# Neighbourhood attention by pairs of heads: scores on the two row halves of TensorE, outputs in the two halves of a bank's partitions

## The chip, the cores and the metric

The kernel runs on one core of one Trainium2 chip. The metric is the device time of one execution in microseconds (us); the median over runs is compared. The engines are PE (TensorE), DVE (VectorE), ACT (ScalarE), POOL (GpSimd) and SP, which issues the weight transfers.

## The reference

The kernel computes a block of a model with 256 rows (4 x 64 positions) of 1024 features: a modulated norm, one input projection, a hyena branch and a neighbourhood attention whose outputs are gated and merged, an expert layer with gathered rows, and two further layers. The change touches the attention alone. Cut to what matters:

```python
def neighbourhood_attention(q, k, v, k_ctx, v_ctx, rpb):    # 8 heads of 64 features
    ...
    s_loc = jnp.einsum('brqhd,brikhd->bhrqik', qg, kg).astype(jnp.float32) * scale + bias.astype(jnp.float32)
    s_loc = jnp.where(col_mask[:, None, :], s_loc, NEG_INF).reshape(B, H, rows, GRID_W, wr * GRID_W)
    s_ctx = jnp.einsum('brqhd,bchd->bhrqc', qg, k_ctx).astype(jnp.float32) * scale
    p = jax.nn.softmax(jnp.concatenate([s_loc, s_ctx], axis=-1), axis=-1).astype(v.dtype)
    ...
    out = (jnp.einsum('bhrqik,brikhd->brqhd', p_loc, vg)
           + jnp.einsum('bhrqc,bchd->brqhd', p[..., n_loc:], v_ctx))
```

For 256 rows a head's scores are 256 x 512: 256 columns for the rows of the grid, with a bias and a mask, and 256 for the context.

## The kernel before

The kernel is written in Bass: each engine has its own instruction stream, and semaphores order them. Around the attention each engine's order is written out by hand, with loops over the eight heads, 0 to 7, in each of which it works on two tiles of 128 rows (`t`).

PE (the `@block.tensor` function) does four things in turn: `half_gates(h)`, half of the input projection for one pair of gate banks, which is no part of the attention and fills PE's time; `na_turned(h)`, the transposes of a head's probabilities; `na_scores(h)`; and `na_out(h)`. Its order in the program, for h from 1 to 8, is gate half h, transposes of head h-1, scores of head h+1, outputs of head h-1. The scores of heads 0 and 1 stand ahead of the loop. An fp32 matmul appears as two MATMUL instructions in the trace, so a head's scores are eight (four matmuls with a contraction over 64 rows of the array) and its outputs eight (four matmuls whose 128 columns hold two heads' values, of which half is read). Weights of the gate halves come as chunks of 512 KB through a ring of six places (`wring`), which SP fills in the order of `weight_order`. ACT makes of each chunk a rounded high part (`w_hi`), and POOL the rest (`w_lo`, in two instructions, one for each half of the columns); PE multiplies both. A ring of four holds these parts. One gate half takes two chunks.

DVE, for each head: bias added and maximum taken, for both tiles (L2036, L2342), the next head's bias masked (L2036), the two reciprocals of the sums (L2349), then three dot products of 128 x 1024 with chunks of `w_adaT` that pass through the same ring (L2324, "ada dots"), for every second head a bias added to two gate banks (L2313), and the low part of the previous head's outputs (L2029). ACT, for each head: exponential of both tiles (L1484, with the sum), normalising of both (L1644), high parts of the weight chunks that are due (L1473), the evacuation of the previous head's transposes (L1484), and the high part of that head's outputs (L1480). Where a high part of a chunk stands on ACT is set by `SplitStream`: ahead of the first wait by which the places that it needs are known to be free.

`psum_order` is the one list of PSUM uses; `NA_BANKS` gives the attention's banks: scores 2 to 5, transposes 6 and 7, outputs 6 and 7, gates 0 and 1.

## Time and profile before

| | us |
|---|---|
| median of 3 runs | 2188.31 (2186.16 to 2191.74) |
| the profiled execution's own time | 2188.61 |
| its span | 2186.8 |
| first scores of the attention begin | 196.59 |
| first matmul of the hyena branch's output product | 285.69 |

The span is what the profile covers of one execution; the execution's own time holds 1.8 us more. In the rows a busy PE is one with a matmul in flight; "idle before <-" says how long an engine stood idle ahead of an instruction and what ended that. All times within the span count from its start. PE's clock has two levels, 1.2 and 2.4 GHz; PEclk in the rows is the share of 2.4 that was granted.

### The profile page before, as it was taken

The numbers are of one execution on the slowest core, as the hardware profiler recorded it, in microseconds if no ns is written. First come the engines' busy times: TensorE is split into PE (matmuls) and PEld (weight loads), VectorE is DVE, ScalarE is ACT, GpSimd is POOL, SyncE is SP. The second block draws the span as 40 slices with busy tenths as digits, with TensorE's granted clock in tenths as the row PEclk, the third lists the DMA queues.
The fourth block names the chain that finished last, engine by engine and source line by source line (L and its number), as shares of the span: only waits on it lengthen the run. The fifth ranks groups of instructions, "written<-read, shape, count | busy, mean of one in ns | idle before, by whom it ended". The sixth has DMA issues, their size and how long they took to land.

```text
span 2186.8 us, 26118 instructions
## 1 busy us (share of the span) xinstructions
PE 1954.6 (89%) x8958; PEld 1426.9 (65%) x8958; DVE 1386.8 (63%) x2856; ACT 1038.4 (47%) x1941; POOL 1036.7 (47%) x840
## 2 busy tenths in 40 slices
PE   6999988797777778678999999999999999998998
PEld 2867767643323333233699777778879977787887
DVE  5758864586666676765377653278854775326887
ACT  4424545322122122121546686466664568845665
POOL 1633586664444444433687567700038865781000
PEclk9999999899999999999999999999999999999999
DMA  8423765899999999999555454545545535454553
GB/s 336 148 87 120 262 239 165 323 410 421 422 421 421 422 421 421 422 421 406 195 178 162 133 175 144 183 145 193 193 155 178 177 127 173 146 182 153 193 193 106
DMA packets 111445, 534.27 MB, mean 244 GB/s; under 512 B 12496, under 2 KB 12880, under 8 KB 77904
## 3 DMA queue, kind: packets, MB, share of 16 engines
q1 hardware_dynamic: 67104, 244.72, 34.0%
q0 software_dynamic: 38720, 275.96, 30.8%
q10 hardware_dynamic: 5488, 11.92, 1.7%
q8 instruction: 72, 1.18, 0.2%
q14 instruction: 61, 0.50, 0.1%
HBM read 531.43 MB, written 1.11 MB: 244 GB/s over the span
## 4 chain that ended last, share of the span: by engine, by line
PE 61%; DMA 22%; ACT 7%; DVE 3%; issue 3%; POOL 3%; ACTq 0%; another core or an unknown queue 0%; DVEq 0%; POOLq 0%; SPq 0%
PE psum L877 59%; DMA pair_rows<-in_peer_uv,arena 12%; DMA arena<-in_peer_uv,arena 6%; DMA wring<-in_peer_uv,arena 3%; ACT w_hi L1473 2%; PE psum L956 2%; ACT arena L1484 1%; POOL w_lo L2901 1%; POOL w_lo L2899 1%; ACT arena L1847 1%; DMA cols<-in_cols 0%; ACT a_parts L1480 0%; DVE arena L2847 0%; ACT arena L1855 0%; ACT arena L1718 0%
## 5 line engine op out<-in xcount | busy, mean ns | idle before, releaser
L877 PE MATMUL psum<-w_hi,a_parts 128*128 128x512 f32 (+1 forms) x2112 | 674.8, 395 | 24.3 <-POOL w_lo L2901 12.6
L2899 POOL TENSOR_TENSOR w_lo<-wring,w_hi 128x512 fp32r<-128x512 f32 x280 | 376.5, 1345 | 524.7 <-ACT w_hi L1473 514.0
L1473 ACT ACTIVATE w_hi<-wring 128x1024 fp32r<-128x1024 f32 (+1 forms) x414 | 431.3, 1053 | 284.5 <-PE psum L877 250.2
L877 PE MATMUL psum<-a_parts,w_hi 128*128 128x256 f32 (+1 forms) x1920 | 479.4, 330 | 9.8 <-DVE a_parts L2031 8.7
L877 PEld LDWEIGHTS psum<-w_hi,a_parts 128*128 128x128 f32 x2112 | 397.8, 189 | 121.1 <-POOL w_lo L2901 15.2
L877 PE MATMUL psum<-w_lo,a_parts 128*128 128x512 f32 (+1 forms) x1056 | 410.6, 389 | 0.0
L877 PE MATMUL psum<-arena 128*128 128x512 f32 (+7 forms) x1148 | 330.5, 451 | 79.5 <-ACT arena L1718 49.4
L2901 POOL TENSOR_TENSOR w_lo<-wring,w_hi 128x512 fp32r<-128x512 f32 x280 | 391.1, 1397 | 0.0
L877 PE MATMUL psum<-a_parts,w_lo 128*128 128x256 f32 x1312 | 371.9, 283 | 0.0
L877 PEld LDWEIGHTS psum<-a_parts,w_hi 128*128 128x128 f32 x1920 | 324.3, 192 | 44.8 <-issue 10.1
L877 PEld LDWEIGHTS psum<-arena 128*128 128x128 f32 (+2 forms) x1148 | 183.1, 198 | 209.6 <-issue 118.0
L877 PE MATMUL psum<-pair_rows,arena 128*128 128x512 f32 x512 | 248.8, 635 | 62.3 <-ACT arena L1718 62.3
L877 PEld LDWEIGHTS psum<-a_parts,w_lo 128*128 128x128 f32 x1312 | 252.1, 192 | 0.7
L877 PEld LDWEIGHTS psum<-pair_rows,arena 128*128 128x128 f32 x512 | 101.0, 202 | 203.6 <-issue 121.1
L877 PEld LDWEIGHTS psum<-w_lo,a_parts 128*128 128x128 f32 x1056 | 200.4, 190 | 42.0 <-issue 3.9
L2943 POOL DMA_INDIRECT pair_rows<-in_peer_uv,arena x128 | 141.9, 1109 | 172.8 <-PE psum L877 164.7
L1953 DVE TENSOR_TENSOR w_lo<-wring,w_hi 128x1024 fp32r<-128x1024 f32 x134 | 160.7, 1223 | 21.9 <-ACT w_hi L1473 17.8
L1713 ACT ACTIVATE arena<-arena 128x4 f32<-128x4 f32 (+2 forms) x69 | 14.3, 207 | 335.3 <-DVE arena L2508 335.3
L1718 ACT ACTIVATE arena<-consts,arena 128x128 f32<-128x128 f32 x256 | 82.3, 390 | 143.4 <-DVE arena L2465 143.4
L2943 POOL DMA_INDIRECT arena<-in_peer_uv,arena x80 | 84.6, 1058 | 102.9 <-PE psum L877 98.3
L877 PE MATMUL psum<-wring,arena 128*128 128x512 f32 x192 | 99.2, 667 | 27.6 <-ACT arena L1718 27.6
L1484 ACT ACTIVATE arena<-psum 128x512 f32<-128x512 f32 (+1 forms) x170 | 81.1, 521 | 68.5 <-PE psum L877 44.6
(266 smaller groups left out, 2077.7 us busy)
## 6 DMA issues: line engine op xcount, KB each, us to landing
wring<-in_w_up SPq DMA_DIRECT2D x88, 512.0 KB, 4.0
wring<-in_w_xbc SPq DMA_DIRECT2D x48, 512.0 KB, 4.3
wring<-in_w_dn SPq DMA_DIRECT2D x44, 512.0 KB, 3.9
wring<-in_w_adaT SPq DMA_DIRECT2D x32, 512.0 KB, 4.4
wring<-in_w_qkv SPq DMA_DIRECT2D x32, 512.0 KB, 3.6
wring<-in_w_z SPq DMA_DIRECT2D x32, 512.0 KB, 3.7
wring<-in_w_g SPq DMA_DIRECT2D x32, 512.0 KB, 3.8
wring<-in_w_ps SPq DMA_DIRECT2D x32, 512.0 KB, 3.9
```

The costliest lines, as they stand in the source:

```text
L877: mm = lambda o, a, b, start, stop: nc.tensor.matmul(o, a, b, start=start, stop=stop, skip_group_check=True)
L956: m = nc.tensor.transpose(o[0:s.shape[-1], j * n:(j + 1) * n], s, ident[0:n, 0:n])
L1473: a.reaches(A(w_hi[:, n % SPLIT_RING, 0:width], wring[:, c % RING, 0:width], ACT.Copy), hi_ready, n + 1)
L1484: a.reaches(A(out_, in_, func, **kw), *read_value(name, i))
L1713: a.reaches(A(pact[:, cols_q], pdot[:, cols_q], ACT.Gelu), S("gelu_ready"), q + 1)
L1718: a.reaches(A(diag[:, n % (2 * BATCH), :], ident, ACT.Copy, scale=pw[:, n % TOPK:n % TOPK + 1]), S("diag_ready"), n + 1)
L1847: a.done(A(Lm[:, i % 2, (4 * half + j) * P:(4 * half + j + 1) * P], rows[:, j * P:(j + 1) * P], ACT.Relu, bias=acs_s[:, h:h + 1], scale=-1.0))
L1953: v.reaches(T.tensor_tensor(w_lo[:, r, 0:width], wring[:, c % RING, 0:width], w_hi[:, r, 0:width].bitcast(F32), ALU.subtract), *low_done(n))
L2899: nc.gpsimd.tensor_tensor(w_lo[:, r, 0:half], wring[:, c % RING, 0:half], w_hi[:, r, 0:half].bitcast(F32), ALU.subtract)
L2901: nc.gpsimd.tensor_tensor(w_lo[:, r, half:width], wring[:, c % RING, half:width], w_hi[:, r, half:width].bitcast(F32), ALU.subtract).then_ ...
L2943: pool.indirect_dma_start(out=pair(n), out_offset=None, in_=d["peer_uv"], in_offset=bass.IndirectOffsetOnAxis(ap=pidx[:, g, j:j + 1], axis ...
```

## The change

PE works on pairs of heads p = 0 to 3. `pair_scores(p)` issues the scores of heads 2p and 2p+1 alternately: one head lies in rows 0 to 63 of the array and the other in rows 64 to 127, and they write different banks. `pair_out(p)` issues the outputs of both heads alternately, each with its own 64 columns of values, into partitions 0 to 63 and 64 to 127 of one bank (bank 7 alone). PE's order for a pair is: gate half 2p+1, transposes of 2p, gate half 2p+2, transposes of 2p+1, scores of the next pair, outputs of this one. Four buffers hold probabilities in place of two, and two hold transposed ones. ACT and DVE read a pair's outputs at once, with 128 partitions.

```diff
-NA_BANKS = {"gate": (0, 1), "nas": (2, 3, 4, 5), "nap": (6, 7), "nao": (6, 7)}
+NA_BANKS = {"gate": (0, 1), "nas": (2, 3, 4, 5), "nap": (6, 7), "nao": (7,)}
...
-        w.extend(("w_adaT", None, DOTS_PER_HEAD * (h - 1) + i, CHUNK, turn[("nao", h - 1)] + 1, True, False)
+        dotted = ("nao", h // 2 - 1) if h % 2 == 0 else ("nap", 2 * h - 1)
+        w.extend(("w_adaT", None, DOTS_PER_HEAD * (h - 1) + i, CHUNK, turn[dotted] + 1, True, False)
...
-    nap = [area(A_M, 2, 512), area(0, 2, 512)]
-    napT = area(A_M + 2560, 4, SEQ)
+    nap = [area(A_M, 2, 512), area(0, 2, 512), area(1536, 2, 512), area(2560, 2, 512)]
+    napT = [area(A_M + 2560, 4, SEQ), area(3584, 4, SEQ)]
...
+        def pair_scores(p_):
+
             for t in range(TT):
-                o = open_("nas", 2 * h + t)
-                q = naqT[s_, p_, tile(t)]
-                mm(o[:, 0:SEQ], q, naqT[s_, 4 + p_, :], True, False)
-                close(mm(o[:, SEQ:2 * SEQ], q, nakcT[s_, p_, :], False, True))
+                o = [open_("nas", 4 * p_ + 2 * s + t) for s in range(2)]
+                rows_s = [slice(64 * s, 64 * s + 64) for s in range(2)]
+                for s, r in enumerate(rows_s):
+                    mm(o[s][:, 0:SEQ], naqT[r, p_, tile(t)], naqT[r, 4 + p_, :], True, False)
+                for s, r in enumerate(rows_s):
+                    close(mm(o[s][:, SEQ:2 * SEQ], naqT[r, p_, tile(t)], nakcT[r, p_, :], False, True))
...
+        def pair_out(p_):
+            for n in range(4 * p_, 4 * p_ + 4):
+                wait_read(pe, "nap", n)
+            o = open_("nao", p_)
             for j in range(4):
-                v = qkv[:, j, D + p_ * P:D + (p_ + 1) * P] if j < 2 else kvc[:, j - 2, 512 + p_ * P:512 + (p_ + 1) * P]
-                m = mm(o[:, 0:SEQ], v, napT[:, j, :], j == 0, j == 3)
+                for s in range(2):
+                    at_ = HD * (2 * p_ + s)
+                    v = qkv[:, j, D + at_:D + at_ + HD] if j < 2 else kvc[:, j - 2, 512 + at_:512 + at_ + HD]
+                    m = mm(o[HD * s:HD * s + HD, 0:SEQ], v, napT[s][:, j, :], j == 0, j == 3)
             close(m)
...
-        na_scores(0)
-        na_scores(1)
-        for h in range(1, NA_HEADS + 1):
-            half_gates(h)
-            na_turned(h - 1)
-            if h + 1 < NA_HEADS:
-                na_scores(h + 1)
-            if h == NA_HEADS:
+        pair_scores(0)
+        for p_ in range(NA_PAIRS):
+            for s in range(2):
+                half_gates(2 * p_ + s + 1)
+                na_turned(2 * p_ + s)
+            if p_ + 1 < NA_PAIRS:
+                pair_scores(p_ + 1)
+            else:
                 pe.wait_ge(S("yh_ready"), HY_T)
                 branch_columns("w_hy_out", 0, 0)
-            na_out(h - 1)
+            pair_out(p_)
...
-        for h in range(NA_HEADS + 1):
-            if h < NA_HEADS:
...
+        for h in range(NA_HEADS):
+            for t in range(TT):
+                due(act, "nas", 2 * h + t)
+                act.wait_ge(S("na_max"), 2 * h + t + 1)
+                if h >= 4:
+                    wait_filled(act, "nap", 2 * h - 8 + t)
...
+            if h % 2 == 0 and h:
+                pair_out(h // 2 - 1)
+            for t in range(TT):
+                i = 2 * h + t
+                act.wait_ge(S("na_inverse"), i + 1)
...
         for h in range(NA_HEADS):
+            if h % 2 == 0 and h:
+                gate_bias(h // 2 - 1)
             for t in range(TT):
...
+            if h % 2 == 0 and h:
+                na_low(h // 2 - 1)
             if h:
                 ada_dots(DOTS_PER_HEAD * (h - 1), DOTS_PER_HEAD * h)
-            if h:
-                if h % 2 == 0:
-                    gate_bias(h // 2 - 1)
-                na_low(h - 1)
```

Two places in the instruction order show what moves. The first is ACT, from heads 2 to 3. The rows with `psum` and 128x512 are a head's two exponentials, those with `arena<-arena` its two normalisings, `a_parts` the high part of outputs, `w_hi` a weight chunk's high part, and 128x4x128 the evacuation of transposes. Before, from the high part of head 0's outputs to the evacuation of head 2's transposes:

```order
L1480 ACTIVATE a_parts<-psum 64x256 [waits psum_filled]
L1484 ACTIVATE arena,small_values<-psum,small_values 128x512 [waits psum_filled,na_max] x2
L1644 ACTIVATE arena<-arena,small_values 128x512 [waits na_inverse] x2
L1473 ACTIVATE w_hi<-wring 128x1024 [waits weights_used,weights_in2,psum_filled]
L1473 ACTIVATE w_hi<-wring 128x1024 [waits weights_used,weights_in3]
L1484 ACTIVATE arena<-psum 128x4x128 [waits psum_filled] x2
L1480 ACTIVATE a_parts<-psum 64x256 [waits psum_filled]
L1484 ACTIVATE arena,small_values<-psum,small_values 128x512 [waits psum_filled,na_max] x2
L1644 ACTIVATE arena<-arena,small_values 128x512 [waits na_inverse] x2
L1473 ACTIVATE w_hi<-wring 128x1024 [waits weights_used,weights_in1,psum_filled]
L1473 ACTIVATE w_hi<-wring 128x1024 [waits psum_filled,weights_in2]
L1484 ACTIVATE arena<-psum 128x4x128 [waits psum_filled] x2
```

And now, from head 2's exponentials to the evacuation of head 3's transposes:

```order
L1488 ACTIVATE arena,small_values<-psum,small_values 128x512 [waits psum_filled,na_max] x2
L1484 ACTIVATE a_parts<-psum 128x256 [waits psum_filled]
L1650 ACTIVATE arena<-arena,small_values 128x512 [waits na_inverse] x2
L1488 ACTIVATE arena,small_values<-psum,small_values 128x512 [waits psum_filled,na_max] x2
L1650 ACTIVATE arena<-arena,small_values 128x512 [waits na_inverse] x2
L1477 ACTIVATE w_hi<-wring 128x1024 [waits weights_used,weights_in1,psum_filled]
L1477 ACTIVATE w_hi<-wring 128x1024 [waits psum_filled,weights_in2]
L1488 ACTIVATE arena<-psum 128x4x128 [waits psum_filled] x2
L1477 ACTIVATE w_hi<-wring 128x1024 [waits weights_used,weights_in0,psum_filled]
L1477 ACTIVATE w_hi<-wring 128x1024 [waits weights_used,weights_in1]
L1488 ACTIVATE arena<-psum 128x4x128 [waits psum_filled] x2
```

The chunks that wait on `weights_in1` and `weights_in2` are those of gate half 4 in both. They stand behind head 3's normalising as before, but no pair of chunks stands between the two heads any more: those of gate half 5 (`weights_in0`, `weights_in1`) follow at once, ahead of the evacuation of head 3's transposes.

The second place is DVE, at heads 2 and 3. The reduce is a maximum over 128x512; `ISA wring` is a dot product; `a_parts` the low part of outputs. Before, from the low part of head 0's outputs:

```order
L2029 TENSOR_TENSOR a_parts<-psum,a_parts 64x256 [waits read_high,psum_filled]
L2036 TENSOR_TENSOR psum<-psum,arena 128x256 [waits bank_read6,psum_filled]
L2342 TENSOR_REDUCE small_values<-psum 128x1 [waits vector_steps]
...
L2349 RECIPROCAL small_values<-small_values 128x1 [waits bank_read3]
L2324 ISA wring,small_values<-wring,dve_junk 128x1024 [waits weights_in5,c_row_ready]
...
L2313 TENSOR_TENSOR arena<-psum,arena 128x512 [waits psum_filled]
L2029 TENSOR_TENSOR a_parts<-psum,a_parts 64x256 [waits read_high,psum_filled]
L2036 TENSOR_TENSOR psum<-psum,arena 128x256 [waits bank_read7,psum_filled]
```

And now:

```order
L2322 TENSOR_TENSOR arena<-psum,arena 128x512 [waits psum_filled]
L2046 TENSOR_TENSOR psum<-psum,arena 128x256 [waits bank_read1,psum_filled]
L2353 TENSOR_REDUCE small_values<-psum 128x1 [waits vector_steps]
...
L2360 RECIPROCAL small_values<-small_values 128x1 [waits bank_read3]
L2039 TENSOR_TENSOR a_parts<-psum,a_parts 128x256 [waits read_high,psum_filled]
L2333 ISA wring,small_values<-wring,dve_junk 128x1024 [waits weights_in5,c_row_ready]
...
L2046 TENSOR_TENSOR psum<-psum,arena 128x256 [waits ada_dots,psum_filled]
L2353 TENSOR_REDUCE small_values<-psum 128x1 [waits vector_steps]
```

The low part of the outputs, once in a pair, moved from ahead of a head's maxima to behind the first head's reciprocals, ahead of its dots; the gate banks' bias moved ahead of the first head's maxima. The three dots stand between the two heads' maxima, as they did.

## Rows read from the trace of the kernel before

**Rows 1.** The page of the profile: the span
```profile
span 2186.8 us, 26118 instructions
```

**Rows 2.** Engines' busy time: the whole stage, then one head of it
```profile
core 0: us, PE busy (x) PEld busy (x) DVE busy (x) ACT busy (x) POOL busy (x), PEclk, DMA share, GB/s
196.59:285.69 89.10, 81.01 (x377) 65.17 (x377) 67.76 (x118) 57.13 (x98) 47.24 (x38) 0.98 0.77 256
234.58:245.16 10.58, 10.35 (x51) 8.25 (x49) 9.25 (x16) 6.03 (x11) 6.77 (x6) 1.00 0.89 285
```

**Rows 3.** TensorE, one head: start, us, instructions, [idle before <-releaser]
```profile
234.58 0.50 PE L877 MATMUL psum<-w_hi,a_parts 128*128 128x512 f32 x1
240.16 1.04 PE L956 MATMUL psum<-consts,arena 128*128 128x128 f32 x8
241.12 1.99 PE L877 MATMUL psum<-arena 64*128 64x256 f32 x8
243.35 1.97 PE L877 MATMUL psum<-arena 128*128 128x256 f32 x8 [0.23 <-ACT arena L1484]
245.16 0.47 PE L877 MATMUL psum<-w_hi,a_parts 128*128 128x512 f32 x1
```

**Rows 4.** Timeline of VectorE: head 3's scores and dots
```profile
225.43 0.43 DVE L2036 TENSOR_TENSOR psum<-psum,arena 128x256 f32<-128x256 f32 x1
227.16 0.69 DVE L2342 TENSOR_REDUCE small_values<-psum 128x1 f32<-128x512 f32 x1
228.82 1.23 DVE L2324 CUSTOM_DVE_ANT_0 wring<-wring,dve_junk 128x1024 f32<-128x1024 f32 x1
231.11 2.29 DVE L2324 CUSTOM_DVE_ANT_0 wring<-wring,dve_junk 128x1024 f32<-128x1024 f32 x1
235.35 0.42 DVE L2029 TENSOR_TENSOR a_parts<-psum,a_parts 64x256 fp32r<-64x256 f32 x1 [1.94 <-ACT a_parts L1480]
```

**Rows 5.** Timeline of ScalarE in the same stretch
```profile
228.47 0.19 ACT L1484 ACTIVATION_READ_ACCUMULATOR arena<-psum,small_values 128x1 f32 x1
229.80 1.99 ACT L1473 ACTIVATE w_hi<-wring 128x1024 fp32r<-128x1024 f32 x2
```

**Rows 6.** Timeline of GpSimd in the same stretch
```profile
230.93 1.38 POOL L2899 TENSOR_TENSOR w_lo<-wring,w_hi 128x512 fp32r<-128x512 f32 x1 [2.23 <-ACT w_hi L1473]
232.29 2.24 POOL L2901 TENSOR_TENSOR w_lo<-wring,w_hi 128x512 fp32r<-128x512 f32 x1
```

**Rows 7.** Timeline: the first two heads' scores
```profile
196.59 2.94 PE L877 MATMUL psum<-arena 64*128 64x256 f32 x16 [0.90 <-ACT arena L1484]
197.73 0.43 DVE L2036 TENSOR_TENSOR psum<-psum,arena 128x256 f32<-128x256 f32 x1 [0.82 <-PE psum L877]
```

**Rows 8.** Timeline of TensorE: full matmuls, then 32-column ones
```profile
31.57 3.67 PE L877 MATMUL psum<-arena 128*128 128x512 f32 x8 [0.35 <-issue]
35.18 1.92 PE L877 MATMUL psum<-wring,dve_junk 128*32 128x512 f32 x16
```

**Rows 9.** Timeline: the second chunk of the second gate half
```profile
210.94 2.23 POOL L2901 TENSOR_TENSOR w_lo<-wring,w_hi 128x512 fp32r<-128x512 f32 x1
```

**Rows 10.** Timeline of TensorE where the hyena branch begins
```profile
285.69 0.47 PE L877 MATMUL psum<-w_hi,a_parts 128*128 128x512 f32 x1 [2.29 <-POOL w_lo L2901]
292.85 1.89 PE L877 MATMUL psum<-arena 128*128 128x256 f32 x8
```

**Rows 11.** Engines' busy time and granted clock: idle stretches and what followed
```profile
272.70:275.08 2.38, 0.00 (x0) 0.03 (x1) 2.38 (x3) 2.04 (x4) 2.29 (x2) 1.00 0.83 282
275.08:279.00 3.92, 3.92 (x18) 3.32 (x19) 1.63 (x4) 1.88 (x3) 3.81 (x3) 1.00 0.88 309
285.69:290.33 4.64, 4.64 (x14) 3.68 (x14) 0.00 (x0) 0.14 (x1) 4.64 (x4) 0.63 0.79 238
419.50:431.20 11.70, 0.07 (x1) 0.00 (x0) 8.58 (x32) 5.80 (x13) 3.35 (x4) 0.66 1.00 419
431.29:437.63 6.34, 6.34 (x9) 2.68 (x10) 6.34 (x18) 1.30 (x6) 0.93 (x1) 0.55 0.99 415
```

More of the change, by code:

```diff
@@ L32 @@
 D_HY, NA_HEADS, HD = 512, 8, 64
+NA_PAIRS = NA_HEADS // 2
 HY_T = D_HY // P
@@ L264, in psum_order @@
     add = lambda name, n=1, first=0: g.extend((name, first + i) for i in range(n))
+    nas_pair = lambda p: g.extend(("nas", 4 * p + 2 * s + t) for t in range(TT) for s in range(2))
     add("mlp"), add("ada"), add("mlp", 2, 1)
@@ L283, in psum_order @@
     add("naT", 8), add("nacT", 4)
-    add("nas", 4)
-    for h in range(1, NA_HEADS + 1):
-        if h % 2 == 0:
-            g.extend([("gate", h - 2), ("gate", h - 1)])
-        g.extend([("nap", 2 * h - 2), ("nap", 2 * h - 1)])
-        if h + 1 < NA_HEADS:
-            g.extend([("nas", 2 * h + 2), ("nas", 2 * h + 3)])
-        if h == NA_HEADS:
+    nas_pair(0)
+    for p in range(NA_PAIRS):
+        add("nap", 2, 4 * p), add("gate", 2, 2 * p), add("nap", 2, 4 * p + 2)
+        if p + 1 < NA_PAIRS:
+            nas_pair(p + 1)
+        else:
             add("mix", 2)
-        g.append(("nao", h - 1))
+        g.append(("nao", p))
     add("mix", 6, 2), add("mT", 4), add("gb", 2), add("mT", 4, 4), add("wout", 4)
@@ L1132, in na_turned @@
                 pe.wait_ge(S("na_prob"), 2 * h + t + 1)
-                transposes("nap", 2 * h + t, [nap[h % 2][:, t, tile(j)] for j in range(4)])
-        def na_out(h):
-            for t in range(TT):
-                wait_read(pe, "nap", 2 * h + t)
-            o = open_("nao", h)
-            p_ = h // 2
+                transposes("nap", 2 * h + t, [nap[h % 4][:, t, tile(j)] for j in range(4)])
+        def pair_out(p_):
+            for n in range(4 * p_, 4 * p_ + 4):
+                wait_read(pe, "nap", n)
+            o = open_("nao", p_)
             for j in range(4):
-                v = qkv[:, j, D + p_ * P:D + (p_ + 1) * P] if j < 2 else kvc[:, j - 2, 512 + p_ * P:512 + (p_ + 1) * P]
-                m = mm(o[:, 0:SEQ], v, napT[:, j, :], j == 0, j == 3)
+                for s in range(2):
+                    at_ = HD * (2 * p_ + s)
+                    v = qkv[:, j, D + at_:D + at_ + HD] if j < 2 else kvc[:, j - 2, 512 + at_:512 + at_ + HD]
+                    m = mm(o[HD * s:HD * s + HD, 0:SEQ], v, napT[s][:, j, :], j == 0, j == 3)
             close(m)
@@ L1165, in branch_columns @@
             columns_of_rows(name, None, [("mix", first + 2 * half), ("mix", first + 2 * half + 1)], [at_, at_], 2)
-        na_scores(0)
-        na_scores(1)
-        for h in range(1, NA_HEADS + 1):
-            half_gates(h)
-            na_turned(h - 1)
-            if h + 1 < NA_HEADS:
-                na_scores(h + 1)
-            if h == NA_HEADS:
+        pair_scores(0)
[5 more added lines that the diff above has]
+                pair_scores(p_ + 1)
+            else:
                 pe.wait_ge(S("yh_ready"), HY_T)
                 branch_columns("w_hy_out", 0, 0)
-            na_out(h - 1)
+            pair_out(p_)
         branch_columns("w_hy_out", 0, 1)
@@ L1188, in gate_rows @@
                 close(m)
-        wait_read(pe, "nao", NA_HEADS - 1)
-        wait_read(pe, "nao", NA_HEADS - 2)
+        for p_ in range(NA_PAIRS):
+            wait_read(pe, "nao", p_)
         for half in range(2):
@@ L1648, in _ @@
                 a.reaches(A(dve_junk[:], dve_junk[:], ACT.Silu), S("c_row_ready"), 1)
-            if h == NA_HEADS:
+            if h == NA_HEADS - 1:
+                na_turned(h - 1)
                 gates_out(range(6))
-            if h >= 1:
+                na_turned(h)
+                pair_out(NA_PAIRS - 1)
+            elif h % 2:
                 na_turned(h - 1)
+                na_turned(h)
         weights_upto(act, "w_hy_out", None, 3)
@@ L2364, in _ @@
                                         op0=ALU.add, op1=ALU.mult), S("ada_cols"), 1)
-        late_dot("nao", NA_HEADS - 1)
+        late_dot("nao", NA_PAIRS - 1)
         dve.wait_ge(S("sig_ready"), 8)
```

42 lines of the change are left out of this document (15 added, 27 removed).

## The prediction, made before the changed kernel ran

> **What bounds the kernel now.** The change touches one stage, the neighbourhood attention, from the first scores at 196.59 us to the first matmul of the hyena branch's output product at 285.69. I read the engines' busy time over it first: TensorE is busy for 81.0 of 89.1 us, and in one head of the steady part for 10.35 of 10.58 at a full clock, while VectorE has 9.25, GpSimd 6.77 and ScalarE 6.03 [rows 2]. So TensorE looks like the bound. Then its own timeline for one head: gate half 4 from 234.58 to 240.16 (5.58 us), transposes of head 3 0.96, scores of head 5 from 241.12 (1.99), outputs of head 3 from 243.35 after an idle of 0.23 that ScalarE ended, next gate half at 245.16 [rows 3]. A head takes 10.58 us, a pair 21.1.
>
> The other engines show that this is half of it. VectorE takes up the scores of head 3 at 225.43, ends their second maximum at 227.16 + 0.69 = 227.85 and goes on to three dot products [rows 4]. ScalarE exponentiates, normalises, and only then, at 229.80, makes the high parts of the two chunks of gate half 4 [rows 5]. GpSimd subtracts the low part of the first chunk in two halves, 230.93 to 234.53 [rows 6]; the second half took 2.24 against 1.38 for the first because it met the third dot, which took 2.29 against 1.23. Gate half 4 starts at 234.58, 0.05 us behind that low part. So two limits lie on top of each other: TensorE's own work, and a chain "maximum, exponential, normalising, high part, low part, gate half" of 234.53 - 227.85 = **6.68 us**. The kernel keeps up because the scores are made a whole head ahead: VectorE had head 3's scores in PSUM long before 225.43.
>
> **The change, part by part.**
>
> Matmuls. Eight instructions for a head's scores took 1.99 us; where heads 0 and 1 already stand behind each other, on the two row halves, sixteen took 2.94, so the second eight added 0.95 and row halves do overlap [rows 7]. For column groups, eight full 512-column matmuls took 3.67 and sixteen on 32 columns 1.92 [rows 8]: these overlap too. So I take half the time for both: for a pair, scores 3.6 to 1.9 and outputs 3.6 to 1.9, thus 3.4 us less TensorE work, 13.6 in four pairs, less some 0.8 that the first pair has already. Changes of tile shape seem free: scores start at 241.12, before the transposes' modelled end at 240.16 + 1.04, and the gate half at 245.16, before that of the outputs [rows 3]. The Trainium skill (TensorEngine Tiling (Array Packing), section Key Properties) says that a change of tiling mode drains TensorE; by that each change would cost something, and the change has three in a pair instead of six, so that it would gain a little more; by the rows the price is 0, and I add nothing.
>
> The order. This is where I see the loss. The scores of heads 2p+2 and 2p+3 now come together, after both gate halves and both transposes of pair p. VectorE still does the maxima of the first head, its three dots, and then the maxima of the second head. And on ScalarE, as the order shows, the high parts for gate half 2p+4 still stand behind the second head's normalising. Before, one head's scores lay in reserve; now VectorE starts a pair with nothing in reserve, and the second gate half of a pair waits for two heads' worth of VectorE and the three dots between them. The loop from one pair's scores to the next pair's:
> - first score instruction to VectorE's first add: 197.73 - 196.59 = 1.1 [rows 7] (six instructions at the paired rate instead of four)
> - first head: add to first dot 228.82 - 225.43 = 3.4 [rows 4], plus 0.6 since the low part of the pair's outputs now stands between: it lasts 0.42, and waits for the high part that ScalarE makes behind the second exponential: 4.0
> - three dots at (231.11 - 228.82)/2 = 1.15, and 0.1 to settle: 3.55. GpSimd has no chunk in hand then (its last two follow the first two of the pair without a gap and end about as the scores begin). If it had, a dot takes 2.29 and this is 4.6.
> - second head: add to the end of the second maximum 227.85 - 225.43 = 2.4
> - the chain measured above: 6.7
> - gate half 5.6, transposes 1.0 [rows 3]
>
> The sum is **24.3 us for a pair, against 21.1**. TensorE has only 1.9 + 1.9 + 5.6 + 1.0 = 10.4 of work between the scores and that gate half, which is ready at 1.1 + 4.0 + 3.55 + 2.4 + 6.7 = 17.75: it stands idle for some 7 us in each pair. What TensorE saves is thus all idle time, and costed at nothing. Queued behind ScalarE's late high parts are the evacuation of the transposes and the next two high parts; nobody needs these before the outputs. The weight ring: the chunk for the late high part replaces one that the third dot frees; the dot comes 2.4 + 2.0 us ahead of that high part, about what a transfer takes to land, so this is a tie, at 0 here.
>
> The start. Up to gate half 2 nothing moves: its second chunk has its low part at 210.94 + 2.23 = 213.17 [rows 9], behind the first two heads' softmax, as before. Now TensorE is done with the first chunk by then, and waits from about 208: second chunk 213.2 to 216.0, transposes to 217.0, scores, first add at 218.1. Two loops more: 266.7. From there without the 1.1: the hyena product starts at 266.7 + 23.2 = 289.9 instead of 285.69 [rows 10]. From there to head 7's outputs were 292.85 - 285.69 = 7.16, and will be 5.6, as no idle comes ahead: 295.5 against 292.85, **+2.6**. Behind the outputs the chain is the same as before. The last dots now meet GpSimd's low parts of that branch; TensorE asks for these only later, so 0 (if it asked at once, up to 1).
>
> The clock. Behind an idle of 2.29 us the granted clock fell, 0.63 of 2.4 GHz in the mean, which is part time at 1.2 GHz, from 285.69 on [rows 10, 11]; twice twelve matmuls took 7.16 instead of 5.58, a price of 1.6. An idle of 2.38 at 272.70 cost nothing (clock 1.00 behind it), and behind one of 11.7 the clock was 0.55 for 6.34 us: 0.45 x 6.34 = 2.85 [rows 11]. So the bounds are 0 and 2.85 for one idle. The new ones (5 us before gate half 2, 7 before gate halves 4, 6 and 8) lie between; nearest is the idle of 2.29, so 1.6 each, four times **+6.4**, all on the loop, since the gate half behind the idle is.
>
> Together 2.6 + 6.4 = +9.0, on the profiled execution's 2188.6 (span 2186.8 [rows 1] and what lies around it), which is 0.3 from the median of the runs shown: **2197.6 us**. All later stages wait on this one by a chain and move with it.
>
> **The rivals.**
> A. TensorE is the bound and the pairs overlap: 13.6 - 0.8 = 12.8 us less, **2175.8**. For it speaks that TensorE is busy 98% of a head. It holds if the second gate half's low part is ready when TensorE comes to it, 10.4 us after the scores; by the rows it is ready at 17.75, so some 7 us of my loop would have to be elsewhere. The Trainium skill (TensorEngine Tiling (Array Packing), section Theoretical Speedup) gives up to twice the speed where a dimension is 64 or less, which is this saving; the overlap in the trace agrees [rows 7, 8]. Chance 0.09.
> B. The loop is as I say but the clock holds through the idle: +2.6, **2191.2**. For it the idle at 272.70; against it two others. Chance 0.14.
> C. The pairs do not overlap, so the change doesn't do what it says: the first close comes 0.5 later in each of four pairs and the last outputs 1.8: +3.8 more, **2201.4**. Against it stand the overlaps seen in [rows 7, 8]. Chance 0.08.
> D. Each idle costs 2.85: 2.6 + 11.4 = +14, **2202.6**. Chance 0.10.
> E. The shift is taken up later, by chunks that then lie ready when the hyena branch asks: up to the 2.29 of idle there, around **2189**. Against it: the same queues restart behind the outputs. Chance 0.04.
>
> **How the numbers follow.** My forecast has 0.55, and its time is the prediction. A measurement of this kernel tells 0.3%, 6.6 us, from no change, that is 2195.2. Slower: nearly all of the forecast (0.51), C and D: 0.69. Within: the forecast's lower end, B and E: 0.22. Faster: A, 0.09. The range leaves out A, E and the far end of D: 2190 to 2204.
>
> **What would show it.** Right: the distance between pairs of scores is 24 to 27 us; TensorE idles about 7 us before gate halves 4, 6 and 8 and 5 before gate half 2, released by GpSimd's low part; granted clock below 1 in these stretches; sixteen scores in about 2.1 us, sixteen 64-column matmuls likewise; VectorE's second maxima end some 11 us after the pair's scores began. Wrong: gate halves back to back, pairs 18 us apart (A); idle at full clock (B). The prediction fails if the high parts on ScalarE come earlier than the second head's normalising, or the dots are not between the two heads' maxima.

## The result, and the profile after

The changed kernel took 2200.86 us (median of 6 runs, 2199.22 to 2204.17), the kernel before in the same runs 2187.23 (6 runs, 2183.76 to 2191.74): slower by a ratio of 1.0064, 95% interval 1.0053 to 1.0076, or 13.6 us. The prediction said slower, 2197.6, between 2190 and 2204.

One thing has to be set straight before profiles are compared. In the profiled executions of this study the first scores begin anywhere between 194.2 and 199.3 us, because the stages ahead vary; in the changed kernel they begin at 194.19, before at 196.59 [rows 7]. I therefore compare **the stage**: from the first scores to the first transposes of the merged rows, TensorE's next work behind the output products. It took 121.5 us before (196.59 to 318.06) and 135.1 after (194.19 to 329.29): 13.6 us more, which is the whole difference of the medians.

Busy times of the changed kernel from the first scores (from their weight load, 0.03 us ahead) to the hyena product, and of one pair of heads (start:end, us, each engine's busy time, granted clock, DMA share):

```profile
core 0: us, PE busy (x) PEld busy (x) DVE busy (x) ACT busy (x) POOL busy (x), PEclk, DMA share, GB/s
194.16:297.10 102.94, 74.32 (x369) 58.20 (x369) 56.67 (x108) 56.31 (x93) 43.36 (x39) 0.83 0.60 210
243.44:270.23 26.79, 19.17 (x98) 14.85 (x97) 14.89 (x29) 12.14 (x22) 11.90 (x11) 0.81 0.61 216
```

Against [rows 2], TensorE has less to do (74.3 for 81.0 us) and takes 13.8 us longer for it; no other engine is nearer to its limit than before. Something makes all of them wait in turn. TensorE's timeline shows where (start, us, instructions, idle before and its releaser):

```profile
210.84 0.79 PE L878 MATMUL psum<-w_hi,a_parts 128*128 128x512 f32 x1 [5.33 <-POOL w_lo L2910]
216.57 2.00 PE L878 MATMUL psum<-arena 64*128 64x256 f32 x16
218.77 1.95 PE L878 MATMUL psum<-arena 128*64 128x256 f32 x16 [0.20 <-ACT arena L1488]
243.44 3.88 PE L878 MATMUL psum<-arena 64*128 64x256 f32 x32
252.83 1.04 PE L957 MATMUL psum<-consts,arena 128*128 128x128 f32 x8
261.49 0.79 PE L878 MATMUL psum<-w_hi,a_parts 128*128 128x512 f32 x1 [7.62 <-POOL w_lo L2910]
270.23 2.00 PE L878 MATMUL psum<-arena 64*128 64x256 f32 x16
302.75 1.95 PE L878 MATMUL psum<-arena 128*64 128x256 f32 x16
```

Sixteen packed scores take 2.00 us and sixteen packed outputs 1.95 (the 3.88 is both in a row); the pairs of scores stand 26.9 and 26.8 us apart, where two heads took 21.1 [rows 3]; and ahead of each second gate half of a pair TensorE stands idle, 5.3 us the first time and 7.6 to 7.8 the others, for a low part from GpSimd. The other engines between two pairs of scores:

```profile
244.61 0.43 DVE L2046 TENSOR_TENSOR psum<-psum,arena 128x256 f32<-128x256 f32 x1 [1.24 <-PE psum L878]
248.22 0.42 DVE L2039 TENSOR_TENSOR a_parts<-psum,a_parts 128x256 fp32r<-128x256 f32 x1 [0.18 <-ACT a_parts L1484]
248.56 1.22 DVE L2333 CUSTOM_DVE_ANT_0 wring<-wring,dve_junk 128x1024 f32<-128x1024 f32 x1
253.91 0.69 DVE L2353 TENSOR_REDUCE small_values<-psum 128x1 f32<-128x512 f32 x1
257.45 1.06 ACT L1477 ACTIVATE w_hi<-wring 128x1024 fp32r<-128x1024 f32 x1 [0.81 <-issue]
258.74 1.06 ACT L1477 ACTIVATE w_hi<-wring 128x1024 fp32r<-128x1024 f32 x1 [0.24 <-DMA wring<-in_w_in]
260.17 1.26 POOL L2910 TENSOR_TENSOR w_lo<-wring,w_hi 128x512 fp32r<-128x512 f32 x1
```

Read downwards this is the loop of the prediction: add, low part of the outputs, three dots, second head's maxima, exponentials and normalising, high part, low part, gate half. The low part at 248.22 waits 0.18 us for its high part, so the outputs and the first head's softmax arrive there together; the high part at 257.45 comes 0.81 us behind ScalarE's last normalising. The row names no releaser for these 0.81 us; the transfers of both chunks were issued from 252.10 on, right behind the third dot, and such chunks landed 5.3 us (median) behind their issue, so the wait is most likely for the chunk in the place that this dot freed. Both near-ties will matter. Last, the granted clock over the four gate halves behind the idles:

```profile
210.84:215.61 4.77, 4.77 (x13) 3.72 (x13) 0.69 (x1) 0.44 (x1) 0.00 (x0) 0.57 0.85 313
235.13:242.48 7.35, 7.35 (x25) 5.86 (x26) 0.69 (x1) 2.12 (x2) 5.48 (x5) 0.75 0.69 232
261.49:269.26 7.77, 7.77 (x24) 6.18 (x25) 0.69 (x1) 2.12 (x2) 5.95 (x5) 0.70 0.65 227
288.26:296.30 8.04, 8.04 (x24) 6.34 (x25) 0.69 (x1) 6.72 (x10) 5.64 (x5) 0.67 0.64 209
```

The chunk at 210.84 took 4.77 instead of 2.79, the whole halves 7.35, 7.77 and 8.04 instead of 5.58: 1.98 + 1.77 + 2.19 + 2.46 = 8.4 us.

### The profile page after: what moved, and what is told of

It reads as the page before. It is cut to its first block, busy times and chain, and to the rows that moved or that the text cites. A ratio compares the mean times of both kernels' runs of the same rounds, so it can differ in the third digit from the quotient of the medians.

```text
span 2197.6 us, 26115 instructions
## 1 busy us (share of the span) xinstructions
PE 1951.8 (89%) x8958; PEld 1419.6 (65%) x8958; DVE 1383.2 (63%) x2852; ACT 1038.7 (47%) x1937; POOL 1036.1 (47%) x840
## 4 chain that ended last, share of the span: by engine, by line
PE 60%; DMA 22%; ACT 7%; DVE 4%; issue 3%; POOL 2%; ACTq 0%; another core or an unknown queue 0%; DVEq 0%; SPq 0%; POOLq 0%
PE psum L878 59%; DMA pair_rows<-in_peer_uv,arena 10%; DMA arena<-in_peer_uv,arena 7%; DMA wring<-in_peer_uv,arena 3%; ACT w_hi L1477 2%; PE psum L957 2%; POOL w_lo L2910 1%; POOL w_lo L2908 1%; ACT arena L1488 1%; ACT arena L1857 1%; DMA wring<-in_w_in 1%; ACT a_parts L1484 1%; DVE wring L2333 1%; DMA cols<-in_cols 0%; ACT arena L1865 0%
## 5 line engine op out<-in xcount | busy, mean ns | idle before, releaser
L878 PE MATMUL psum<-arena 128*128 128x512 f32 (+8 forms) x1148 | 325.0, 458 | 74.2 <-ACT arena L1728 49.2
L878 PEld LDWEIGHTS psum<-arena 128*128 128x128 f32 (+3 forms) x1148 | 173.9, 196 | 208.4 <-issue 127.4
L878 PE MATMUL psum<-pair_rows,arena 128*128 128x512 f32 x512 | 244.4, 626 | 57.1 <-ACT arena L1728 57.1
```

The costliest lines, as they stand in the source:

```text
L878: mm = lambda o, a, b, start, stop: nc.tensor.matmul(o, a, b, start=start, stop=stop, skip_group_check=True)
```

## The experiments

All in one table. The kernel before was run again beside each group of experiments (17 to 21 runs of it, median 2186.3 to 2187.8), and the ratios are to it. The medians of the others are of 4 to 12 runs; as the kernel before moved by 1.5 us from group to group, smaller differences between two rows say nothing.

| kernel | stage, us | median, us | ratio, 95% interval |
|---|---|---|---|
| before | 121.5 | 2187.2 | 1 |
| changed | 135.1 | 2200.9 | 1.0064 (1.0053 to 1.0076) |
| order alone, nothing packed | 146.6 | 2213.4 | 1.0123 (1.0102 to 1.0144) |
| the same, low part behind the dots | 138.5 | 2203.4 | 1.0071 (1.0053 to 1.0089) |
| scores packed, outputs whole | 144.0 | 2211.8 | 1.0120 (1.0103 to 1.0137) |
| changed, TensorE kept busy | 130.8 | 2197.9 | 1.0049 (1.0031 to 1.0068) |
| changed, short dots | 127.2 | 2191.5 | 1.0022 (1.0009 to 1.0034) |
| before, short dots | 122.4 | 2187.7 | 1.0003 (0.9992 to 1.0015) |
| changed, other ring order | 128.7 | 2194.3 | 1.0039 (1.0026 to 1.0052) |
| scores early | 136.1 | 2203.5 | 1.0070 (1.0051 to 1.0090) |
| scores early, high parts later | 118.8 | 2186.8 | 0.9994 (0.9984 to 1.0004) |
| order of before, outputs by pairs | 120.7 | 2186.7 | 0.9994 (0.9985 to 1.0003) |
| mended order | 112.6 | 2178.1 | 0.9949 (0.9935 to 0.9964) |
| mended order, nothing packed | 117.1 | 2182.5 | 0.9975 (0.9966 to 0.9984) |

The stage is taken from one profile each, and a profiled run can lie off its kernel's median (2191.3 for 2197.9 with TensorE kept busy, 2200.1 for 2191.5 with short dots). Even so the differences of the stage follow those of the medians within 3 us, so what was tried acts in this stage.

**The order alone.** The packing is taken out, the order stays:

```diff
-                for s, r in enumerate(rows_s):
-                    mm(o[s][:, 0:SEQ], naqT[r, p_, tile(t)], naqT[r, 4 + p_, :], True, False)
+            for s in range(2):
+                for t in range(TT):
+                    mm(o[:, 0:SEQ], naqT[r, p_, tile(t)], naqT[r, 4 + p_, :], True, False)
...
-                    m = mm(o[HD * s:HD * s + HD, 0:SEQ], v, napT[s][:, j, :], j == 0, j == 3)
+                    m = mm(o[:, SEQ * s:SEQ * s + SEQ], v, napT[s][:, j, :], j == 0, j == 3)
```

> The changed order without the packing: each head's scores as four matmuls in a row on one row half, tile by tile, and each head's outputs as four matmuls of 128 columns, so that high and low parts of an output are read in two pieces. The theory (a loop through the vector engine, the ring and the gate halves sets the pace, the packing only lengthens an idle of TensorE): the first score tile is ready a little sooner (0.75 us of matmuls against 1.1), the high and low parts a little later (0.5 us), the last outputs 1.7 us longer, the idles before the even gate halves 2.7 us shorter; pair distance 26.5 to 27.2 us as after, time 0 to 4 us over the changed kernel's 2200.9, ratio to before 1.006 to 1.008. The rival (the packing's saving counts, and the new order costs more than the +13.7 that is seen): 3.4 us of matmuls back per pair, pair distance 30, time some 13 us over the changed kernel's, ratio 1.012.

The rival had it: 12.6 us over the changed kernel, pairs 29.8 and 30.2 us apart. So the order alone costs 27 us, the packing gives 12.6 of them back, and "the saved time is idle" is wrong. The profile of this run says why. VectorE, ahead of the dots:

```profile
250.37 0.43 DVE L2047 TENSOR_TENSOR psum<-psum,arena 128x256 f32<-128x256 f32 x1 [1.24 <-PE psum L878]
256.75 0.88 DVE L2321 TENSOR_TENSOR a_parts<-psum,a_parts 64x256 fp32r<-64x256 f32 x2 [2.95 <-ACT a_parts L1629]
257.66 1.23 DVE L2342 CUSTOM_DVE_ANT_0 wring<-wring,dve_junk 128x1024 f32<-128x1024 f32 x1
```

VectorE waits 2.95 us for the high part of outputs that end at 255.83, and only then come the dots, 7.3 us behind the first add instead of 3.95. TensorE's scores and outputs *are* in the loop, through the low part that the order puts ahead of the dots. The next two runs test this.

**The low part behind the dots**, in the unpacked kernel:

```diff
+            if h:
+                ada_dots(DOTS_PER_HEAD * (h - 1), DOTS_PER_HEAD * h)
             if h % 2 == 0 and h:
                 na_low(h // 2 - 1)
-            if h:
-                ada_dots(DOTS_PER_HEAD * (h - 1), DOTS_PER_HEAD * h)
```

> The run of the changed order without the packing, with one edit: the low part of a pair's outputs stands behind the three dots of the next pair's first head instead of ahead of them. In the profile of that run the vector engine waited 2.95 us for the high part before the low part, and the dots started 7.3 us behind the first addition, against 3.95 in the changed kernel. The theory (the unpacked scores and outputs cost their 3.3 us per pair because the low part stands ahead of the dots, which are in the loop): the dots start 3.3 us behind the first addition, pair distance 30 becomes 26 to 27, stage 10 to 13 us shorter, time 2200 to 2204. The rival (the matmuls' own time is what counts): within 3 us of 2213.4.

Pairs 27.1 us apart, 2203.4: 10.0 of the 12.6 us come back with one block of lines moved and no matmul packed.

**Outputs whole, scores packed.** The outputs' half of the first edit alone:

```diff
-                    m = mm(o[HD * s:HD * s + HD, 0:SEQ], v, napT[s][:, j, :], j == 0, j == 3)
+                    m = mm(o[:, SEQ * s:SEQ * s + SEQ], v, napT[s][:, j, :], j == 0, j == 3)
```

> The changed kernel with the scores packed and the outputs not (each head's outputs as matmuls of 128 columns into its own half of the bank's columns, the high and low parts read in two pieces). The theory (outputs are in the loop by the low part ahead of the dots): the outputs end 1.75 us later, the high part in two pieces adds 0.4 and the low part 0.45, so the dots start 2.2 to 2.6 us later, pair distance 29 to 29.4, time 7 to 10 us over the changed kernel's 2200.9: some three quarters of the 12.6 us that the packing is worth in this order. The rival (half of it is the scores'): 5 to 6.5 us over.

11.0 us over the changed kernel, a little more than expected: nearly all that the packing is worth in this order. What is left for the scores' packing, 1.6 us, lies within the intervals of the two runs and is not shown.

**TensorE kept busy.** This asks what the clock is worth:

```diff
+        def keep_busy(p_):
+            for _ in range(7 if p_ else 4):
+                mm(bank("nas", 4 * p_)[:, 0:512], naqT[:, 0, 0:P], naqT[:, 0:2, :], True, True)
...
+                if s:
+                    wait_read(pe, "nas", 4 * p_)
+                    keep_busy(p_)
                 half_gates(2 * p_ + s + 1)
```

> The changed kernel with matmuls that nobody reads (fp32, 128 columns by 512, into a score bank whose exponentials are done) at the start of each of the four long idles of TensorE, four before the first and seven before the others, some 3.7 and 6.4 us of work. The theory (the four idles make the clock fall and each costs the next gate half about 2 us, 8.4 us in all, which lies in the loop): granted clock 1.00 over the four gate halves, 5.6 us each instead of 7.4 to 8.0, pair distance 25 us instead of 26.8, time 6 to 8.5 us below the changed kernel's, ratio to before 1.0025 to 1.0035. The rival (the clock isn't what makes the loop longer, since the gate half waits for the low parts of the second chunk from GpSimd anyway): gate halves faster but the time within 2 us of the changed kernel's, ratio 1.0055 to 1.0075.

One pair and the same four gate halves of this run:

```profile
243.00:267.56 24.56, 22.97 (x111) 15.77 (x110) 15.06 (x29) 12.32 (x22) 12.44 (x12) 1.00 0.65 236
212.63:215.66 3.03, 3.03 (x14) 2.48 (x15) 0.69 (x1) 0.00 (x0) 0.00 (x0) 1.00 0.86 306
236.41:242.19 5.78, 5.78 (x26) 4.72 (x27) 0.69 (x1) 2.07 (x4) 2.79 (x3) 1.00 0.85 297
261.04:266.76 5.72, 5.72 (x26) 4.72 (x27) 0.69 (x1) 2.12 (x2) 3.69 (x4) 1.00 0.85 300
285.61:291.39 5.78, 5.78 (x26) 4.72 (x27) 0.69 (x1) 5.53 (x9) 3.67 (x3) 1.00 0.83 308
```

The granted clock is 1.00 in all five stretches, that is 2.4 GHz, the gate halves last what they lasted before (2.9 and three times 5.6 us up to the transposes; the stretches shown reach some 0.2 us into those), and this pair 24.6 us, close to the 24.3 that the prediction gave for a full clock; the pair ahead of it still took 26.5. But the stage is only 4.3 us shorter and the median 2.9, between the expected 6 to 8.5 and the rival's 2. Half of the price was covered by other waits. In the first pair ScalarE now stood 6.9 us for a chunk in transfer:

```profile
216.77 1.06 ACT L1485 ACTIVATE w_hi<-wring 128x1024 fp32r<-128x1024 f32 x1 [6.93 <-DMA wring<-in_w_in]
```

The evacuation ahead of the first outputs was queued behind it, and TensorE waited 1.89 us for that. Later the hyena product stopped twice, 0.58 and 1.36 us, for chunks whose low parts were not ready.

**Short dots**, in the changed kernel and in the one before (15/16 of each early dot product is left out):

```diff
-                v.reaches(T.tensor_tensor_reduce(out=w, in0=w, in1=dve_junk[:], scale=1.0, scalar=0.0, op0=ALU.mult,
+                some = D if n >= ADA_DOTS - LATE_DOTS else 64
+                v.reaches(T.tensor_tensor_reduce(out=w[:, 0:some], in0=w[:, 0:some], in1=dve_junk[:, 0:some], scale=1.0,
...
```

> The changed kernel with the 24 early dot products of this stage taken over 64 of their 1024 columns (the sums are not those of the reference; what is left out is 15/16 of each early dot product; transfers, waits and counts stay). The theory (the three dots between the two heads of a pair are in the loop with 3.6 us): each falls to about 0.2 us, but the ring's transfers then come one behind the other, so 1.5 to 3 us less per pair, pair distance 24 to 25.3, time 5 to 12 us below the changed kernel's. The rival (the vector engine has over 8 us of idle per pair, so its dots aren't on the path): within 2 us of the changed kernel's.

> The kernel before with the 24 early dot products over 64 of 1024 columns (15/16 of each is left out), the same edit that took 9.3 us from the changed kernel. The theory (before, TensorE binds the heads with 0.65 us of idle each and the dots lie beside it): 0 to 4 us below the kernel before. The rival (the dots are in a loop there too): 8 us or more below.

9.3 us less in the changed kernel (pairs 24.4 and 23.9 us apart), nothing in the one before. The dots lay beside TensorE's work before; the change put them into the loop.

**Another order of the ring.**

```diff
+    for c in range(NA_PAIRS):
+        for kp in range(4):
...
+            w.append(("w_in", None, 12 + 4 * c + kp, CHUNK, done, kp == 3, True))
+        for i in range(2 * DOTS_PER_HEAD):
...
+            w.append(("w_adaT", None, 2 * DOTS_PER_HEAD * c + i, CHUNK, turn[dotted] + 1, True, False))
```

> The changed kernel with another order of the weight ring alone: the four gate chunks of a pair of heads stand together ahead of the pair's six dot-product chunks, so that the chunks of the even gate half take the places that the dots of the head before it free (before: the place of the third dot of the first head, freed in the middle of the loop); ScalarE takes the high part of the second of them ahead of the second head's exponentials, and GpSimd issues one bias transfer earlier. The theory (the loop of a pair closes through the dots of its first head, the transfer into the place that they free and the parts of that chunk): the idles of 7.6 to 7.8 us before the even gate halves fall to 0 to 3, the clock stays at 1.00 or nearly, pair distance 17.5 to 21, time 18 to 28 us below the changed kernel's 2200.9, ratio to before 0.991 to 0.997. The rival (the loop closes through the second head's exponentials and what waits behind them on ScalarE, or dots and low parts that meet take the gain): pair distance 24 or more, time 2192 to 2200.

6.6 us less, as the rival had it (2192 to 2200, pairs 24 us apart or more): the second pair's scores came 14.8 us behind the first instead of 22.4, but the next ones after 24.8 and 26.6. Part of what took the rest back stands in VectorE's and GpSimd's rows:

```profile
242.31 4.43 DVE L2335 CUSTOM_DVE_ANT_0 wring<-wring,dve_junk 128x1024 f32<-128x1024 f32 x1
246.67 1.21 DVE L2335 CUSTOM_DVE_ANT_0 wring<-wring,dve_junk 128x1024 f32<-128x1024 f32 x1
241.85 1.30 POOL L2912 TENSOR_TENSOR w_lo<-wring,w_hi 128x512 fp32r<-128x512 f32 x1
243.10 1.30 POOL L2910 TENSOR_TENSOR w_lo<-wring,w_hi 128x512 fp32r<-128x512 f32 x1
244.36 1.29 POOL L2912 TENSOR_TENSOR w_lo<-wring,w_hi 128x512 fp32r<-128x512 f32 x1
250.27 1.06 ACT L1477 ACTIVATE w_hi<-wring 128x1024 fp32r<-128x1024 f32 x1 [7.19 <-DMA wring<-in_w_in]
```

A dot that begins inside a row of low parts ends 1.1 us behind the last of them: the two engines do not share, one stands. The chunk that waits for this dot's place is then in transfer until ScalarE takes it up at 250.27, 3.6 us later; ScalarE has waited 7.2 us for it. The Trainium skill (SBUF — State Buffer, section Who interferes with whom) says that a VectorE instruction with two inputs in SBUF contends with a GpSimd instruction that reads SBUF, the second fully blocked until the first ends; the rows agree in that the dot stands (1.22 us alone and 4.43 here), and show that it stood through three such instructions and not through one.

**The scores early.** Here the packing stays and the order changes, so that the loop opens:

```diff
-            if p_ + 1 < NA_PAIRS:
-                pair_scores(p_ + 1)
+                if s == 0 and p_ + 1 < NA_PAIRS:
+                    pair_scores(p_ + 1)
...
-            if h % 2 == 0 and h:
-                gate_bias(h // 2 - 1)
...
+            if h % 2 and h > 1:
+                gate_bias(h // 2 - 1)
             if 0 < h < NA_HEADS - 1:
                 masked_bias(h + 1)
```

ScalarE's order, not shown here, changes with it: it takes the next pair's first exponentials ahead of the second head's evacuation.

> The packing kept, and the order changed so that the loop opens: a pair's scores are issued right behind the transposes of the first head of the pair before, ahead of the second gate half; the vector engine takes the gate bias and the low part of the outputs behind the second head's maxima; ScalarE takes the next pair's first exponentials ahead of the second head's evacuation; GpSimd issues one bias transfer later. The theory (the order made the loop, not the packing): the idles before the even gate halves go, what is left per pair is TensorE's 17.1 us (two gate halves 11.2, transposes 1.9, scores 2.0, outputs 1.95), 15 to 16 us on the vector engine and about 16 us of transfers; pair distance 17.5 to 20, clock 1.00 in the stage, time 20 to 30 us below the changed kernel's, 2171 to 2181, ratio to before 0.992 to 0.997. The rival (another wait takes the loop's place, the ring's transfers or GpSimd's low parts): pair distance 21 or more, time 2185 to 2195.

A miss: 2203.5, outside both forecasts. ScalarE and TensorE:

```profile
217.98 1.06 ACT L1478 ACTIVATE w_hi<-wring 128x1024 fp32r<-128x1024 f32 x1 [7.19 <-DMA wring<-in_w_in]
223.76 3.68 PE L879 MATMUL psum<-arena 128*64 128x256 f32 x16 [6.29 <-ACT arena L1489]
```

The high part of a chunk still in transfer stood at the head of ScalarE's queue, with the exponentials of scores that lay ready behind it. The next run changes the one line that sets where such high parts stand:

```diff
-        dotted = ("nap", 2 * h - 1)
+        dotted = ("nao", h // 2 - 1) if h % 2 == 0 else ("gate", h)
```

> The run with the scores issued early, with one edit: the turn at which ScalarE may take the high part of a chunk that waits for a dot's place in the ring is a step later, so that it stands behind the next head's exponentials and normalisations, not ahead of them. In the profile of that run ScalarE stood 7.2 us before such a high part with the exponentials of scores that were there behind it, and TensorE then 6.3 us before the outputs. The theory (that wait at the head of ScalarE's queue is what took the gain of the open loop): pair distance 25 to 32 becomes 19 to 22, time 2184 to 2192, 11 to 19 us less. The rival (dots and low parts, which took 2.2 to 2.3 us each where they met instead of 1.2 and 1.3, hold it): 2196 to 2203.

2186.8, 16.7 us less, as the theory had it; the third pair's scores came 24.3 us behind the second's, the fourth's 19.5 behind the third's. With the packing and an open loop the kernel is level with the one before.

**Outputs by pairs in the order of before**, scores a head at a time and two heads ahead; the edit is shown against the kernel before:

```diff
-            na_out(h - 1)
+            if h % 2 == 0:
+                pair_out(h // 2 - 1)
```

> The order of the kernel before with half of the change: each head's scores are issued as before, whole, two heads ahead; gate halves, dots and parts stand as before; only the outputs are packed, two heads into the two halves of the bank's partitions, once per pair behind the second head's transposes, with one high and one low part. The theory (before, TensorE binds this stage with under 0.7 us of idle a head, and the order of the change, not its packing, made the loop): per pair two outputs of 1.84 us become one of 1.95, so 1.7 us of TensorE less in each of four pairs, pair distance 21.1 becomes 19.4 to 20, time 4 to 7 us below the kernel before, ratio 0.997 to 0.998. The rival (dots, low parts and ring set 21 us per pair too, TensorE only happens to be as long): within 2 us of the kernel before.

The rival: no difference that the interval tells from none. A row of VectorE points to what took the 1.7 us per pair:

```profile
248.36 0.42 DVE L2038 TENSOR_TENSOR a_parts<-psum,a_parts 128x256 fp32r<-128x256 f32 x1 [4.49 <-ACT a_parts L1486]
```

It waits 4.49 us for the pair's outputs, where it waited 1.94 for one head's [rows 4], with the next head's maxima queued behind, and gate halves 4 and 6 then wait 1.7 us each for low parts. That this wait is the cause is not shown: a low part further back was not tried.

**The mended order.** Three waits that the profile of the run before last shows (scores early, high parts later), mended together; turns in the ring and on GpSimd that move with them are left out here:

```diff
+                weights_upto(act, "w_hy_out", None, 1)
                 gates_out(range(6))
             na_turned(2 * p_ + 1)
+            if p_ == 0:
+                weights_upto(act, "w_in", None, 17)
...
+            if h % 2 and h > 1:
+                gate_bias(h // 2 - 1)
             for t in range(TT):
...
-            if h % 2 and h > 1:
-                gate_bias(h // 2 - 1)
             if 0 < h < NA_HEADS - 1:
```

> The run before (scores issued early, high parts behind the exponentials, which tied with the kernel before) with three waits mended that its profile shows: ScalarE takes the high parts of the hyena product's first two chunks ahead of the six sigmoids (TensorE waited 4.5 us for them and then ran that product at the low clock, 7.9 us for 5.7), evacuates the first pair's second transposes ahead of two high parts that wait for transfers (4.1 us of wait before the first outputs), and the vector engine takes the gate bias ahead of the second head's maxima (1.5 us of wait for the gate banks in two pairs). The theory (the order is what set the time all along; each wait mended shows in the stage): stage 7 to 11 us shorter, time 2176 to 2181, under the kernel before by a ratio of 0.995 to 0.998. The rival (dots and low parts meet all the more, and the transfers behind the stage take the rest back): 2183 to 2189.

2178.1, as the theory had it: 9.5 us under the kernel before and 22.8 under the changed one. The three were not tried one at a time. Its pair from 227.55:

```profile
227.55:246.06 18.51, 17.05 (x97) 13.43 (x96) 17.95 (x30) 12.02 (x22) 13.43 (x12) 1.00 0.95 311
```

In 18.5 us VectorE is busy for 17.95, TensorE for 17.05 and the DMA engines for 95%: in this pair several limits lie close together, and TensorE's longest wait in it is 0.94 us.

**The mended order without the packing**, by the edit of the order alone:

> The mended order without the packing: each head's scores as four matmuls in a row, each head's outputs 128 columns wide, read in two pieces. The theory (in an order whose loop is open TensorE's own work comes near to binding a pair, 17.1 us packed and 19.8 unpacked against some 18 to 19.5 of vector engine and GpSimd): 1 to 3 us per pair, time 5 to 11 us over the mended one. The rival (vector engine and GpSimd set the pair's 19.5 us and the packing is worth nothing here): within 3 us of the mended one.

2182.5: in this order the packing is worth 4.4 us, a little under the 5 expected. Of the 9.5 us that the mended order gains on the kernel before, it is the smaller half.

## Why the prediction came out as it did, step by step

**The matmuls.** Right: packed scores 2.00 us for a pair, packed outputs 1.95, no price for a change of tile shape (32 instructions of both kinds in 3.88). The count of six such changes in a pair before was wrong, though it has no term in the sum: [rows 3] show two in a head, into the scores and out of them, so four.

**"What TensorE saves is thus all idle time, and costed at nothing."** This step failed. Its sum was hardly touched, because the loop was worked out with the packed outputs in it (the 0.6 for the low part). But the statement is wrong: in this order the packing is worth 12.6 us, 11.0 of them by the outputs, since the low part of the outputs stands ahead of the dots.

**The loop of a pair**, 24.3 us at a full clock. Right, and right in its pieces for the pair from 243.44: scores to add 1.17 (1.1 predicted), add to dots 3.95 (4.0), dots 3.62 (3.55), second head 2.42 (2.4), chain to the gate half 6.89 (6.7), gate half at its full clock 5.6, transposes 0.97 (1.0); kept at full clock, the same pair took 24.56. The ring, costed as a tie, was lost by 0.8 us on ScalarE; most of it came back on GpSimd, whose low part met only the end of a dot in its first half and none in its second (1.63 and 1.26 us against 1.38 and 2.24 [rows 6]). The short dots show that the dots are in the loop; the ring order speaks for the ring, most clearly in the first pair.

**The start.** First to second pair of scores 22.4 us, 22.0 predicted with its idle; the difference is the clock.

**The clock**, 1.6 us for each of four idles, 6.4. The mis-sized term: the gate halves paid 1.98, 1.77, 2.19 and 2.46, 8.4 in all. And its bookkeeping was too simple in the other direction: with the price taken away only 4.3 us of the stage came back, since other waits lay right behind.

**Up to the last outputs** the stage was 302.75 - 194.19 = 108.6 us against 292.85 - 196.59 = 96.3: +12.3, and +9.0 predicted. Of the 3.3 between, 2.0 are the clock; 0.5 is the masked bias of the first pair, which met a low part on GpSimd (1.76 us for 0.68); the rest lies in the tie of the ring and in the last loop.

**Behind the outputs**: "0, up to 1" for late dots that meet low parts. It was 1.3, 26.5 us for 25.2. The last of these dots ahead of the merged rows took 1.33 us before and 2.32 after:

```profile
313.29 1.33 DVE L2324 CUSTOM_DVE_ANT_0 wring<-wring,dve_junk 128x1024 f32<-128x1024 f32 x1 [0.89 <-DMA wring<-in_w_adaT]
```

```profile
323.55 2.32 DVE L2333 CUSTOM_DVE_ANT_0 wring<-wring,dve_junk 128x1024 f32<-128x1024 f32 x1 [1.14 <-DMA wring<-in_w_adaT]
329.29 1.09 PE L957 MATMUL psum<-consts,arena 128*128 128x128 f32 x8 [2.67 <-DVE arena L2387]
```

That the new order brings this is not shown. In the kernel before with short dots, whose late dots are whole, the same stretch took 26.5 us too, and this dot 2.23, so the 1.3 us may hang on where this dot happens to meet a low part, in the order of before as well.

**The rivals.** A fell with the idles of 7.6 us, B with the clock's rows, C with the 2.00 and 1.95 us of the packed matmuls, E with a loss behind the outputs instead of a gain; D's 2.85 per idle was too much for each of the four (at most 2.46). Against the kernel before, +9.0 was forecast and +13.6 measured: 3.3 more up to the last outputs and 1.3 behind them. The forecast's time lies only 3.3 us under the median because it was added to one execution of 2188.6, 1.4 over the median of the kernel before; that part of the closeness is luck.

## What to carry to other kernels

A change that saves time on an engine also moves work; the order that it needs can cost more than it saves, and has to be costed as a loop through all queues: what stands behind what, and which of it comes back to the start. Whether saved time is worth anything is asked of the instruction that waits for it, not of the engine's idle time: here the outputs' saving passed through one subtraction on VectorE. And an instruction that waits for a transfer belongs in its queue behind whatever is ready: the one line that moved such turns was worth 16.7 us.

## What was not expected of the hardware

A waiting dot lost to several low parts in turn: 4.43 and 3.31 us in the run with the other ring order, where a dot that met low parts mostly took 2.3 (one low part's worth).

Idles of about the same length had different prices. In the run of outputs by pairs, gate halves 4 and 6, behind idles of 1.73 and 1.74 us, took 7.21 and 5.58, at a mean granted clock of 0.76 and 1.00; with TensorE kept busy, three idles of 1.6 were followed by a clock of 1.00; an idle of 2.26 in the mended order was followed by a mean clock of 0.77 over 7.42 us. In this stage of these runs idles of 1.5 to 2.3 us cost the gate half behind them nothing in some places and up to 1.8 us in others, and every one of over 5 us cost 1.5 or more.

A gate chunk landed 5.3 us (median, between 215 and 270 us) behind its issue in the changed kernel and 4.6 before, with the same bytes, though the DMA engines are busy for only 61% of the pair. A likely reason, not tested: the ring frees three places with each group of dots, so that transfers come in bursts and wait for each other.
